# Gate rows of the mLSTM made inside the linear attention, norm work split up, and buffers of its own for the last pair

## What was changed

The gate rows move from the mLSTM into the second direction of the linear attention: VectorE makes them beside the masking of scores, ScalarE the log-sigmoid two places earlier, in buffers that are free at that time. Where TensorE had seven places before the transposes of the rows and one behind them, it has none before and three behind; the gates' Silu and Sigmoid move into later mLSTM places. In run 0, seven of the first 21 places of `project_tokens(1)` advance the head groups by two. The feed-forward norm of run 0 is squared beside the output projection's adds and spread after the first features; its scaling is split over two features. The scaling of the last run's feed-forward norm is split over 16 places of run 2's feed-forward part. In run 3 the held-back down products of run 2 follow the first up projection. The last pair of run 3 puts its second tile's up products ahead of the down products of the pair before, and keeps its activations in hh and hl of sequence 0 rather than in acth and actl. VectorE adds the down products of pair 9 after the last activation. Engine programs whose new lines only mirror those shown are left out.

```diff
+FFN_PLACES = 16
+EARLY_SCALE = {FFN_PLACES * (EARLY_OUT + 2) - 4 + o: k for k, o in enumerate((1, 2, 4, 5, 7, 8, 10, 11, 14))}
...
+def bare_place(half):
+
+    return half < 21 and half % 3 == 2
...
+def last_pair(n, pair):
+
+    return n == N_RUN - 1 and pair == NP - 1
...
-            if j:
-                units += [(n, "d", j - 2), (n, "d", j - 1)]
-            units += [(n, "g", j + 1), (n, "v", j + 1)]
+            downs = [(n, "d", j - 2), (n, "d", j - 1)] if j else []
+            ups = [(n, "g", j + 1), (n, "v", j + 1)]
+            units += ups + downs if last_pair(n, j // 2) else downs + ups
...
+        def act_parts(n, j):
+
+            h, l = (hh[0], hl[0]) if last_pair(n, j // 2) else (acth, actl)
+            return h[:, j % 2, :], l[:, j % 2, :]
...
+                    if n == N_RUN - 1 and pair == 0:
+                        for _ in down(n - 1, NP - 1):
+                            pass
                     yield from up(n, "v", 2 * pair)
-                    if pair:
+                    if pair and not last_pair(n, pair):
...
+                    if last_pair(n, pair):
+                        yield from down(n, pair - 1)
...
-                for _ in range(7):
-                    yield
                 pe.wait_ge(rc_ready, n + 1)
                 for i, src in enumerate((ri, mm_rows)):
                     for tt in range(SB):
                         tr = pe.transpose(ps[:, 4 + i, tt * GROWS:(tt + 1) * GROWS], src[:, tt * P:(tt + 1) * P],
                                           ident[0:GROWS, 0:GROWS])
                     tr.then_inc(ct_psum, 1)
+                yield
+                yield
                 yield
                 pe.wait_ge(ct_ready, 2 * n + 2)
...
-            for _ in project_tokens(1):
+            for half, _ in enumerate(project_tokens(1)):
                 next(others)
+                if bare_place(half):
+                    next(others)
...
-                    if o == 1 and n:
+                    if o == 1 and 1 <= n < N_RUN - 1:
...
-                        if f == 2:
+                        if f == 0:
                             sum_squares(m)
-                        elif f == 4:
+                        elif f == 1:
                             spread(m)
...
-                    for _ in range(11):
+                    for p in range(11):
+                        if d == 1 and p == 4:
+                            act.wait_ge(yf_ready, n + 1)
+                            link(act.activation(fl[:], yf[:], ACT.Abs))
+                            link(act.activation(fl[:], fl[:], ACT.Exp, scale=-1.0))
+                        elif d == 1 and p == 5:
+                            act.activation(fl[:], fl[:], ACT.Ln, bias=ones[0:GROWS, 0:1]).then_inc(fl_ready, 1)
                         yield
...
+                def gate_rows():
+                    dve.tensor_scalar(yf[:], small[64:64 + GROWS, :], vec[64:64 + GROWS, l, V_GBF:V_GBF + 1], None,
+                                      ALU.add).then_inc(yf_ready, 1)
+                    link(dve.tensor_scalar(ri[:], small[0:GROWS, :], vec[0:GROWS, l, V_GBI:V_GBI + 1], None, ALU.add))
+                    link(dve.memset(Fc[:], 0.0))
+                    link(dve.memset(mm_rows[:], 0.0))
+
+                def forget_rows():
+                    dve.wait_ge(yf_ready, n + 1)
+                    dve.wait_ge(fl_ready, n + 1)
+                    link(dve.scalar_tensor_tensor(fl[:], yf[:], 0.0, fl[:], ALU.min, ALU.subtract))
+
+                def scan_rows(d):
+                    rows = slice(32 * d, 32 * d + MH)
+                    rev = slice(None, None, -1) if d else slice(None)
+                    lf, ig = fl[rows, :][:, rev], ri[rows, :][:, rev]
+                    link(dve.tensor_tensor_scan(mm_rows[rows, :][:, rev], lf, ig, 0.0, ALU.add, ALU.max))
+                    link(dve.tensor_tensor_scan(Fc[rows, :][:, rev], ones[rows, 0:1].to_broadcast([MH, SEQ]), lf, 0.0,
+                                                ALU.mult, ALU.add))
+
+                def row_differences():
+                    link(dve.tensor_tensor(yf[:], Fc[:], mm_rows[:], ALU.subtract))
+                    dve.tensor_tensor(ri[:], ri[:], Fc[:], ALU.subtract).then_inc(rc_ready, 1)
...
+                    if d:
+                        gate_rows()
...
                     mask_scores(b1, d, 0)
+                    if d:
+                        forget_rows()
                     yield
                     mask_scores(b1, d, 1)
+                    if d:
+                        scan_rows(0)
                     yield
                     mask_scores(b1, d, 2)
+                    if d:
+                        scan_rows(1)
                     yield
                     mask_scores(b1, d, 3)
+                    if d:
+                        row_differences()
...
-                dve.tensor_scalar(yf[:], small[64:64 + GROWS, :], vec[64:64 + GROWS, l, V_GBF:V_GBF + 1], None,
-                                  ALU.add).then_inc(yf_ready, 1)
-                link(dve.tensor_scalar(ri[:], small[0:GROWS, :], vec[0:GROWS, l, V_GBI:V_GBI + 1], None, ALU.add))
-                link(dve.memset(Fc[:], 0.0))
-                link(dve.memset(mm_rows[:], 0.0))
-                link(dve.tensor_copy(Rs[32:64, :], ident[32:64, 64:65].to_broadcast([32, SEQ])))
+                dve.tensor_copy(Rs[32:64, :], ident[32:64, 64:65].to_broadcast([32, SEQ])).then_inc(Rs_zeroed, 1)
...
-                dve.wait_ge(yf_ready, n + 1)
-                dve.wait_ge(fl_ready, n + 1)
-                link(dve.scalar_tensor_tensor(fl[:], yf[:], 0.0, fl[:], ALU.min, ALU.subtract))
-                yield
-                scan_rows(0)
-                yield
-                scan_rows(1)
-                yield
-                link(dve.tensor_tensor(yf[:], Fc[:], mm_rows[:], ALU.subtract))
-                dve.tensor_tensor(ri[:], ri[:], Fc[:], ALU.subtract).then_inc(rc_ready, 1)
...
-                        if f == 1:
+                        if f == 0:
                             roots(m)
-                        elif f == 2:
-                            for k in range(KT):
+                        elif f in (1, 3):
+                            for k in range(2 * f - 2, 2 * f + 2):
                                 high(m, s, k)
...
-                        if f == 1:
+                        if f == 0:
                             rotate(1, 0)
-                        elif f == 2:
                             diagonal(m)
-                            for k in range(KT + 1):
+                        elif f in (2, 4):
+                            for k in range(2 * f - 4, 2 * f if f == 2 else KT + 1):
                                 scale_rows(m, s, gain, k)
-                        elif f in (4, 5, 6):
-                            rotate(1, f - 3)
+                        elif f in (3, 6, 7):
+                            rotate(1, f // 3 + f // 7)
...
+                for place, _ in enumerate(feed_forward(n)):
+                    if n == N_RUN - 2 and EARLY_SCALE.get(place, KT) < KT:
+                        high(norm_ffn(n + 1), 1 - s, EARLY_SCALE[place])
...
+                        scale_rows(norm_ffn(n + 1), 1 - s, vec[:, n // NSEQ, V_FFN:V_FFN + KT], EARLY_SCALE[place])
...
+                if n == N_RUN - 1:
+                    for o in range(KT):
+                        add_down(n, NP - 2, o)
```

More of the change, by code:

```diff
@@ L234, in build @@
             gla.append(g[:7] + g2[1:])
+            rows = region(M_BYTES, [
+                (f"below_rows{s}", [P, 12, SEQ], F32), (f"mm_rows{s}", [GROWS, SEQ], F32),
+                (f"G_rest{s}", [P, 3, SEQ], F32), (f"yf{s}", [GROWS, SEQ], F32),
+                (f"ri{s}", [GROWS, SEQ], F32), (f"fl{s}", [GROWS, SEQ], F32), (f"Fc{s}", [GROWS, SEQ], F32)])
             m = region(M_BYTES, [
-                (f"yf{s}", [GROWS, SEQ], F32), (f"ri{s}", [GROWS, SEQ], F32),
-                (f"fl{s}", [GROWS, SEQ], F32), (f"Fc{s}", [GROWS, SEQ], F32),
-                (f"mm_rows{s}", [GROWS, SEQ], F32), (f"Rs{s}", [RROWS, SEQ], F32R),
+                (f"Rs{s}", [RROWS, SEQ], F32R), (f"below_CT{s}", [P, 5, SEQ], F32),
                 (f"CT{s}", [P, SB, GROWS], F32), (f"EM{s}", [P, SB, GROWS], F32),
@@ L245, in build @@
                 (f"ql2{s}", [P, 2, SEQ], F32R)])
-            mls.append(m + m2[1:])
+            mls.append(rows[3:] + rows[1:2] + m[:1] + m[2:] + m2[1:])
             if s == 1:
@@ L310, in build @@
         gsig_ready, go_scaled, gla_done = sem("gsig_ready"), sem("go_scaled"), sem("gla_done")
+        Rs_zeroed = sem("Rs_zeroed")
         sel_loaded, sel_ready, yf_ready, fl_ready = (
@@ L591, in down @@
                     for i in range(2):
-                        mm = passes3(ps[:, 2 + o % 2, :], weights(slots[i], o), (acth[:, i, :], actl[:, i, :]),
+                        mm = passes3(ps[:, 2 + o % 2, :], weights(slots[i], o), act_parts(n, 2 * pair + i),
                                      i == 0, i == 1)
@@ L1077, in high_part @@
```

(111 more changed lines are left out.)

1 line of the change is left out of this document (removed).

## What the kernel has to compute

```python
def mlstm_direction(q, k, v, i_pre, logf):       # chunks of 64 tokens
    ...
    def step(carry, inp):
        c_st, n_st, m_st = carry
        qc, kc, vc, ic, fc = inp
        fcum = jnp.cumsum(fc, axis=-1)
        log_d = jnp.where(mask, fcum[..., :, None] - fcum[..., None, :] + ic[..., None, :], -jnp.inf)
        inter = fcum + m_st[..., None]
        m_t = jnp.maximum(inter, jnp.max(log_d, axis=-1))
        ...
def mlstm_mixer(q, k, v, o_pre, gates, gate_b, norm_g):
    ...
    gp = (gates.astype(f32).reshape(b, s, 4, MLSTM_HEADS) + gate_b.astype(f32)).transpose(2, 0, 3, 1)
    lf_f = jax.nn.log_sigmoid(gp[2])
    lf_b = jax.nn.log_sigmoid(gp[3])
    ...
def encoder_layer(x, ...):
    h = rms_norm(x, norm_mix_g)
    proj = h @ w_in
    ...
    attn = axial_gqa_attention(...)
    gla = gla_mixer(bq, bk, bv, bg, ba, gla_gate_w2, gla_gate_b, gla_norm_g)
    mls = mlstm_mixer(cq, ck, cv, co, cg, mlstm_gate_b, mlstm_norm_g)
    mixed = jnp.concatenate([attn.astype(x.dtype), gla.astype(x.dtype), mls.astype(x.dtype)], axis=-1)
    x = x + mixed @ w_out
    u = centred_dwconv(rms_norm(x, norm_ffn_g) @ w_up, conv_w, conv_b)
    gate, val = jnp.split(u, 2, axis=-1)
    return x + (jax.nn.silu(gate) * val) @ w_down
```

## Where the time went without the edit

| what | value |
|---|---|
| median of three runs | 2862.94 us |
| the profiled execution / its span | 2860.45 / 2858.6 us |
| TensorE busy | 2685.1 us (94%), granted clock 0.974 |
| VectorE, ScalarE, GpSimd busy | 1720.7 (60%), 1256.4 (44%), 948.2 us (33%) |
| the chain that ended last, by engine | PE 75%, DVE 14%, ACT 7%, issue 3% |
| TensorE's wait before the last down products | 4.67 us |
| one scan of VectorE over 512 tokens (4 partitions) | 2.0 and 2.2 us |

### Its profile

One profiled execution on the slowest core, in us unless ns is written; L12 is line 12 of the kernel. 1 busy time (PEld: TensorE's weight loads), 2 busy tenths in 40 slices (PEclk: granted clock), 3 DMA queues, 4 the chain that ended last, 5 costly groups with the idle time before them and its releaser, 6 DMA issues.

```text
span 2858.6 us, 39442 instructions
## 1 busy us (share of the span) xinstructions
PE 2685.1 (94%) x16160; PEld 2218.7 (78%) x16160; DVE 1720.7 (60%) x2584; ACT 1256.4 (44%) x1903; POOL 948.2 (33%) x392
## 2 busy tenths in 40 slices
PE   6998979799989999999989999999998999899998
PEld 6777868577877889977868788986787878688887
DVE  4676644777686455457777545537777745544444
ACT  3353532465474333265555433336636523333332
POOL 3321204322222443422322344342223244344442
PEclk9999969899999999999999999999999999999999
DMA  4210223112212323221211323231121222232222
GB/s 159 75 53 31 66 70 123 62 50 67 66 59 89 103 89 127 96 67 53 68 65 61 109 89 133 83 104 46 58 67 65 96 82 95 74 125 96 96 96 74
DMA packets 71532, 234.89 MB, mean 82 GB/s; under 512 B 7720, under 2 KB 9896, under 8 KB 71224
## 3 DMA queue, kind: packets, MB, share of 16 engines
q1 hardware_dynamic: 63872, 216.83, 22.4%
q10 hardware_dynamic: 7480, 15.53, 1.8%
HBM read 220.80 MB, written 8.39 MB: 80 GB/s over the span
## 4 chain that ended last, share of the span: by engine, by line
PE 75%; DVE 14%; ACT 7%; issue 3%; DMA 0%; SPq 0%; POOL 0%; ACTq 0%; DVEq 0%
PE ps L447 21%; PE ps L448 20%; PE ps L449 20%; PE ps L829 3%; PE ps L685 2%; PE ps L695 2%; DVE x L1695 1%; PE ps L628 1%; DVE prob L1745 1%; DVE t L1597 1%; PE ps L716 1%; PE ps L740 1%; DVE accv L1612 1%; DVE accv L1615 1%; ACT whi L949 1%
## 5 line engine op out<-in xcount | busy, mean ns | idle before, releaser
L441 POOL TENSOR_TENSOR wlo<-raw,whi 128x1024 fp32r<-128x1024 f32 x388 | 948.0, 2453 | 1885.4 <-ACT whi L949 1885.4
L447 PE MATMUL ps<-hh,wlo 128*128 128x512 f32 x1952 | 788.1, 404 | 20.8 <-DVE qkG L1513 9.7
L448 PE MATMUL ps<-hl,whi 128*128 128x512 f32 x1952 | 766.4, 393 | 0.0
L449 PE MATMUL ps<-hh,whi 128*128 128x512 f32 x1952 | 766.4, 393 | 0.0
L447 PEld LDWEIGHTS ps<-hh,wlo 128*128 128x128 f32 x1952 | 370.1, 190 | 109.9 <-issue 31.0
L949 ACT ACTIVATE whi<-raw 128x1024 fp32r<-128x1024 f32 x388 | 399.2, 1050 | 122.9 <-PE ps L449 83.5
L449 PEld LDWEIGHTS ps<-hh,whi 128*128 128x128 f32 x1952 | 369.6, 189 | 79.9
L448 PEld LDWEIGHTS ps<-hl,whi 128*128 128x128 f32 x1952 | 370.5, 190 | 76.2 <-issue 3.6
L1695 DVE TENSOR_TENSOR x<-x,ps 128x512 f32<-128x512 f32 x352 | 240.0, 685 | 247.8 <-PE ps L449 247.2
L447 PE MATMUL ps<-acth,wlo 128*128 128x512 f32 x704 | 289.7, 412 | 49.8 <-DVE x L1695 32.0
L448 PE MATMUL ps<-actl,whi 128*128 128x512 f32 x704 | 280.5, 398 | 0.0
(11 more groups left out here) (224 smaller groups left out, 3350.0 us busy)
## 6 DMA issues: line engine op xcount, KB each, us to landing
raw<-d_w_ffn SPq DMA_DIRECT2D x264, 512.0 KB, 3.2
raw<-d_w_units SPq DMA_DIRECT2D x124, 512.0 KB, 3.3
d_x_out<-x SPq DMA_DIRECT2D x32, 256.0 KB, 4.2
x<-d_x_in ACTq DMA_DIRECT2D x2, 2048.0 KB, 10.4
x<-d_x_out ACTq DMA_DIRECT2D x2, 2048.0 KB, 11.0
x<-d_x_in SPq DMA_DIRECT2D x8, 256.0 KB, 5.2
x<-d_x_in SPq DMA_DIRECT2D x4, 512.0 KB, 4.9
mR<-d_sel ACTq DMA_DIRECT2D x4, 400.0 KB
```

The lines of the kernel that those rows point to most:

```text
L441: pool.tensor_tensor(wlo[:, u % SPLIT, :, :], raw[:, u % RAW, :].rearrange("p (k c) -> p k c", k=KT), whi[:, u % SPLIT, :, :].bitcast(F32) ...
L447: pe.matmul(out, stat[1], mov[0], start=first, stop=False)
L448: pe.matmul(out, stat[0], mov[1], start=False, stop=False)
L449: return pe.matmul(out, stat[0], mov[0], start=False, stop=last)
```

## Expected

The prediction took TensorE to bound the kernel, with a lower clock after its standstills. Gains of 24 + 14 + 11 + 15 + 2 = 66 us, less some 9 us of costs, gave 2806 us, range 2782 to 2836.

## Timing with the edit

The edit saved 1.8% of the run time.

The change makes the kernel faster: 2812.23 us, the median of four runs (2810.83 to 2814.62), against 2863.77 us, a ratio of 0.982 with a 95% interval of 0.9803 to 0.9837. That is 51.5 us less; 2806 us had been forecast, with a range of 2782 to 2836 us.

A forecast was written before the change was run, and what follows sets the result against it.

The forecast's parts named there:

- Gate rows: Transposes opening the mLSTM: nearly all of TensorE's 21.9 us wait for VectorE's rows goes, with some low clock; 24 us gain.
- Run 0's bare stretch: 380 to 420 us, half clock: fewer mLSTM places and doubled places cut bare places from 18 to 6; 15 us gain.
- The first feed-forward norm: First feed-forward part: TensorE waits 9.7 us on VectorE; norm work two features earlier saves about 11 us.
- The last feed-forward part: Two waits, 11.3 us, for activations and normalised x: spread scaling and an earlier first projection remove most; 14 us gain.
- The tail: End of the kernel: hides 2 of its 4.67 us, as only two down products can go before their adds wait.
- The cost against it: Some 9 us lost: doubled places thin the linear attention's cover, and scans (2.0 and 2.2 us each) delay residual adds.

The follow-up runs named there:

- run 2: Not a follow-up kernel: one of the numbered stretches within every kernel, counted from 0, the third; it has no measured time of its own.
- run 1: Not a follow-up kernel: one of the numbered stretches within every kernel, counted from 0, the second; it has no measured time of its own.

## Looking back

### Why the prediction was right, and where its steps were not

The forecast of 2806 us with a range of 2782 to 2836 held the measured 2812.23 us; 57 us had been forecast as gain and 51.5 were measured. The main cause: TensorE bounds the kernel, the engines do the same work as before, and TensorE waits less and runs at a higher clock. Its idle time fell by 36.4 us and its busy time, through a granted clock of 0.982 instead of 0.974, by 11.7 us. The largest part is the gate rows: with only these put back into the mLSTM, and the rest of the change kept, the kernel took 2836.1 us, 23.9 us more (16.7 us by the profiled execution of that kernel, whose executions lie 12 us apart). That the sum came so near is in part luck: three terms fell short by 2.9, 4.8 and 1.2 us and 4.6 us were counted twice, 13.5 us in all, and 9 us had been deducted for costs that came in another form.

- **Gate rows, forecast 24 us, measured 23.9 us; the reasoning was only half right.** The prediction said that the wait of TensorE's row transposes, 21.9 us in four, goes and stays gone. It went, but 21.8 us of waits in four came up a few places later, on the first head's weighted scores. What was gained in its stead came from waits that the prediction did not count: the down products' waits on residual adds fell from 32.0 to 11.7 us when the mLSTM and gather moved five places forward against the feed-forward pair; gather's own waits gave 8.4 us of that back (6.9 to 15.3 us). So the match of the size is luck. The reasoning itself holds where the head loop keeps its old place: with the rows made early and five more places between their transposes and the first head, the kernel took 2801.76 us, 34.3 us less than with the rows put back. In run 1 the 5.7 us wait on the rows was gone there, no other had come for it, and the adds' waits were the same (10.8 against 10.7 us). Part of the 34.3 us is run 0, where fewer places stay bare.
- **The step that failed is the silent one, that three lead places, those between the row transposes and the first head, are enough.** Before, eight places stood ahead of the first head, and the seven in which VectorE made the rows had also hidden the head's other preliminaries: the norm of the linear attention, the split of queries and keys, table loads, masks. With five more places behind the transposes the kernel took 2801.76 us, 10.5 us less than with three; with the same five places idle ahead of them, which puts the head loop in the same place of the pair but leaves the lead short, 2816.23 us. The 14.5 us between these two go with the short lead; where in the pair the preliminaries are made differs too, and no run separates that. With two more lead places it took 2790.96 us, the shortest time of all: three places are not the best lead for this change, and how much of these 21.3 us is lead and how much place in the pair is open.
- **What fills the lead is not ScalarE alone.** With two table loads of ScalarE (1.28 us each) taken out of the lead, its exponential and square root left out, the time was 2811.11 us, no different: ScalarE then stood 1.50 us for VectorE's masks. VectorE in turn had been held in a small operation, 1.71 us instead of 0.17, until GpSimd's low part of a weight unit was done. How long the lead would be without that hold is open. The Trainium skill, in "ScalarE: Activation LUTs", section "What ACT_TABLE_LOAD costs", gives some 1283 ns for the load, which the 1.28 us here agree with; its further 1380 ns of drain for every switch is not seen here, where a load starts 0.01 to 0.02 us behind the operation ahead of it and the next one 0.01 to 0.06 us behind the load.
- **Run 0's bare stretch, forecast 15 us, measured 15.2 us up to the first gather, but with an overlap.** The 15.2 us contain run 0's wait on the gate rows, 4.6 us, which the 24 us had counted already, so that the bare places themselves gave 10.6 us. The seven doubled places, in which the heads advance by two, are worth 6.7 us: without them the kernel took 2818.94 us. The projections' products now last until 396 us, 4 us before gather, where 42 us had been bare; up to 395 us the clock is 1.00, and the 12 us behind that, still bare, ran at 0.63, where 40 us had run at 0.50 and 0.52.
- **The first feed-forward norm, forecast 11 us, measured 8.1 us.** The 9.7 us wait went, but the sum of squares, moved ahead, now makes TensorE wait once, 5.1 us (a clock of 0.86 from 450 to 475 us).
- **The last feed-forward part, forecast 14 us, measured 9.2 us.** Both waits before, 5.1 and 6.2 us, were for activations of run 2's last pairs; the first of them came behind the lump in which VectorE scaled the normalised x, so the lump acted through the activations and not through the x itself. Of these 11.3 us only 0.5 us are left, as forecast, but the scaling spread over places now stands on VectorE between the residual adds, and two down products wait 2.4 us for them; the clock falls there again, to 0.75 from 2400 to 2410 us.
- **The tail, forecast 2 us, measured 0.8 us.** As the prediction said, only two down products go ahead of the last activations; the next one waits for its residual add, which stands behind them, 4.1 us where the wait had been 4.67.
- **The cost against it, forecast 9 us for scans that delay residual adds and for thinner cover in the linear attention.** The adds' waits went the other way, down by 20.3 us, and with the head loop in its old place they are only 1.7 us longer with the earlier scans than without (40.5 against 38.8 us). The price of a scan was also too high: 2.0 and 2.2 us are means of two operations each in run 0, one of 1.21 us and one of 2.78 or 3.18; in runs 1 to 3 of the kernel before every one took 1.21 or 1.22 us. In run 0's linear attention new waits of 2.8 and 0.4 us came. The real costs were the first head's wait and gather's.

### What to carry to other kernels

A wait in a pipeline of places hides whatever else its engines do meanwhile: before the wait is taken away together with its places, list the other preliminaries that ran under it, and leave places for the longest of their chains, which may pass through an engine that seems uninvolved, as GpSimd here. Moving a side program against the main one shifts its collisions everywhere, so a change of place needs a run at two or three offsets; here 3, 5 and 8 places between the row transposes and the first head gave 2812, 2791 and 2802 us. In a sum of forecast terms, one wait may belong to two of them.

### What the runs showed of the hardware

The same operation of VectorE, the product of two operands in SBUF (128x512), took 0.69 us in one tile and 2.25 us in another, from 772.00 us on, while GpSimd made the low part of a weight unit from 771.35 to 773.70 us. Operations with one operand in PSUM kept their 0.75 us. The stretch lies right ahead of the weighting that TensorE waits for in run 1. This agrees with what the Trainium skill says in "GPSIMD Engine Reference", section "Specifications", that GpSimd's way to SBUF is shared with VectorE and contends with its instructions that have two SBUF inputs; no run here took the contention away. A scaling of a 128x16 tile by a constant, which has one input, was stretched as well: 0.17 us with GpSimd idle, 0.57 and 1.71 us when it started beside GpSimd's operation, and in both of these it ended 0.03 us behind that operation.
